# Plain first groups, lagging down products and down results piece by piece in a streaming encoder step

## The chip, the cores and the metric

One core of a Trainium2 chip runs the whole program. TensorE multiplies (PE in the views), ScalarE (ACT), VectorE (DVE) and GpSimd (POOL) work on what it needs and leaves, SyncE (SP) issues most transfers. The metric is device time in microseconds (us), the median of several executions.

## The reference

One step of a one-layer encoder on 16 meta tokens, 1024 prompt frames and 32 frames of a running stream: 1072 tokens of D = 1024 that the kernel treats together. Two feed-forward blocks (D_FF = 2816) stand around a mixer of sparse attention and a recurrence.

```python
def swiglu(x, wg, wu, wd):
    return (jax.nn.silu(x @ wg) * (x @ wu)) @ wd

def ffn_step(h, g, b, wg, wu, wd):
    return layer_norm(ALPHA * h + 0.5 * swiglu(h, wg, wu, wd), g, b)

def mixer_output(h, oa, orec, gates, gn, wa, wb, wo, ln_g, ln_b):
    ...
    mixed = (jax.nn.sigmoid(ga) * (oa @ wa) + jax.nn.sigmoid(gb) * (ob @ wb)) @ wo
    return layer_norm(ALPHA * h + mixed, ln_g, ln_b)
...
        hp = ffn_step(hp, ln1_g[l], ln1_b[l], ffn1_wg[l], ffn1_wu[l], ffn1_wd[l])
        (q, k, v, qi, ki, wi), rec, gates = mixer_inputs(hp, w_in[l], lb_all[l])
        oa = attend_prompt(q, qi, wi, k, v, ki)
        orec, Sp = recur_prompt(*rec)
        hp = mixer_output(hp, oa, orec, gates, g_norm[l], w_a_proj[l], w_b_proj[l], w_out[l], ln2_g[l], ln2_b[l])
        hp = ffn_step(hp, ln3_g[l], ln3_b[l], ffn2_wg[l], ffn2_wu[l], ffn2_wd[l])
```

## The kernel before

**Products.** Every fp32 product is three matmuls of a narrower type: head by head, head by rest and rest by head, where the head of an operand is its rounded copy and the rest what is left (`product3`, L70). Heads of weights are made on ScalarE (`split`, L412), rests on GpSimd (`rest`, L421). Activations are cut into four pieces of 268 tokens, each the width of a matmul.

**Feed-forward block** (`Ffn`, L304; ffn1 in `front`, L756; ffn2 at the end of `back`, L2465). 11 groups of 256 hidden columns. In a group, gate (u = 0) and up (u = 1) are each one 2 by 2 block product by the Strassen-Winograd scheme: seven block products o = 0 to 6 for each half s of the tokens, 14 results of 12 matmuls. Their operands are sums of weight blocks (`add`, VectorE) and of token blocks (`x_sums`, made once in group 0). Between products, results leave their banks as copies on ScalarE (`d0_copy`, `d2_copy`, `u2_copy`) and as sums on VectorE (`c11_sum`, `c22_sum`, `c21_sum`); product 4 waits for the u2 copy, product 5 for the d2 copy. Then silu, the product of gate and up (`prod`), its head (`hid_head`, ScalarE) and its rest (`hid_rest`, VectorE), for the blocks "11", "22", "21", "12", two halves each. Then 32 down results of 6 matmuls (`down`), each added to y by VectorE (`sums`). A group is 2 x 168 + 192 = 528 matmuls. Group 0 has an order of its own for gate (`START`), as its token operands are only then being made.

**Weights.** A group has 18 operands: 0 to 6 for gate, 7 to 13 for up, 14 to 17 for down. They pass through a ring of six slots; a slot comes free when the results that read it are done (`slot_free`). Raw weights arrive by three transfers of 1 MB, of gate, up and down; raw and raw_dn are one place in memory, so SP issues `load_down` (L394) only after the rest of operand 13. ScalarE's order in a group is written out by hand in `act_gate`, `act_up` (L645) and `act_ahead`, VectorE's in `dve_gate`, `dve_up` and `dve_down`.

**Front.** Token rows are loaded and transposed by TensorE (`ld.turn`), with group 0's products in between. After the last group a layer norm (`Norm`, L192: mean and variance on TensorE, centring and scaling on VectorE, squares and shift on ScalarE) runs piece by piece between the down results and the first blocks of the projection h @ w_in (`index_and_project`).

**Back.** The mixers' output: four pairs i of two output tiles; for a pair 8 up results `up(i, x)` (24 matmuls each), which `mix` gates into an operand, and 4 x 8 down results `down(i, n)`, n a piece, added to y by `sums`. 384 matmuls a pair. Raw weights for up and for down have one buffer each, loaded a tile at a time. Then a layer norm and ffn2, whose group 0 starts while that norm goes on.

Of the kernel before, what the change touches and what calls it, by code (L numbers as in the profile page):

```python
# [144 lines left out]
class Load:  # L145
# [3 lines left out]
    def __init__(self, c, dram, banks):  # L149
        self.c, self.dram = c, dram  # L150
        rows = [(c.HID_HI, 4), (c.H_LO + 13824, 5)]
# [4 lines left out]
        self.turned, self.y_done = c.sem("ld_turned"), c.sem("ld_y")  # L156
# [14 lines left out]
    def turn(self, pe, t):  # L171
# [4 lines left out]
        if t >= 2:  # L176
            pe.wait_ge(self.y_done, t - 1)
# [5 lines left out]
    def copies(self, act, t):  # L183
        t0, n = TT[t]
        act.wait_ge(self.turned, t + 1)
        for q in range(2):
            ins = act.activation(self.c.y[:, 4 * q:4 * q + 4, t0:t0 + n],
                                 self.psT[t % 2][q][:].rearrange("p (k t) -> p k t", k=4)[:, :, 0:n], ACT.Copy)
        ins.then_inc(self.y_done, 1)


class Norm:  # L192
# [74 lines left out]

    def heads(self, act, n):
        for q in range(2):
            self.shift(act, n, q)  # L270
            act.wait_ge(self.shifted, KD * n + 4 * q + 4)
            act.activation(self.cols(self.c.h_hi, n, 4 * q, 4 * q + 4), self.cols(self.c.y, n, 4 * q, 4 * q + 4),
                           ACT.Copy).then_inc(self.hi_done, 1)
# [13 lines left out]
    def centre(self, dve, n):  # L287
        dve.wait_ge(self.mean_mm, n + 1)
        for q in range(2):
            y = self.cols(self.c.y, n, 4 * q, 4 * q + 4)  # L290
            dve.tensor_tensor(y, y, self.bank(n).unsqueeze(1).broadcast_to([P, 4, PW]), ALU.subtract).then_inc(self.centred, 1)

    def scale(self, dve, n):
        dve.wait_ge(self.sd_done, n + 1)
        dve.reciprocal(self.rstd[:], self.sd[:]).then_inc(self.rstd_done, 1)
        dve.wait_ge(self.rstd_done, n + 1)
        dve.wait_ge(self.centred, 2 * n + 2)
        dve.wait_ge(self.sq_done, 4 * n + 4)
        for q in range(2):
            y = self.cols(self.c.y, n, 4 * q, 4 * q + 4)  # L300
            dve.tensor_tensor(y, y, self.rstd[:].unsqueeze(1).broadcast_to([P, 4, PW]), ALU.mult).then_inc(self.scaled, 1)


class Ffn:  # L304
# [154 lines left out]
    def x_sums(self, dve, s, ks=range(4)):  # L459
# [3 lines left out]
        for k in ks:  # L463
            if k:
                dve.wait_ge(self.xsum_done, 4 * s + k)
# [2433 lines left out]
```

## Time and profile before

| | us |
|---|---|
| median of three runs (lowest, highest) | 2778.4 (2775.4, 2781.34) |
| the profiled execution | 2786.36 |
| its span, first to last instruction | 2784.7 |
| PE busy in it | 2568.4 (92%) |
| DVE, ACT, POOL busy | 1633.1, 978.3, 786.2 |
| mean granted TensorE clock | 0.963 of full |

The profiled execution is one of its own; times inside it are read against its own span. Busy PE counts matmuls in flight, at whatever clock was granted. A timeline's row has the start, the length, engine, line, operation and count (x), and in brackets the idle time before it with the instruction that released it. A row of windows has start:end, length, the busy time and instructions of PE, PEld (weight loads), DVE, ACT and POOL, the granted TensorE clock (1.00 is full), the share of the DMA engines and GB/s.

### The profile page before, as it was taken

The page shows a single profiled execution, that of the slowest core. Times are in us where ns is not written, and L with a number is a line of the kernel's source. Part 1 is how long each engine was busy: PE and PEld are TensorE (multiplying, and loading weights), DVE is VectorE, ACT ScalarE, POOL GpSimd, SP SyncE. Part 2 cuts the span into 40 slices and gives each one's busy share as a digit, 9 for nine tenths or more (in the row PEclk, how much of TensorE's full clock was granted, in tenths as well). Part 3 has the DMA queues.
Part 4 walks back from the last instruction along what each step waited for, and adds up shares of the span by engine and source line. Part 5 has one row for each costly group of instructions (what it writes and reads, how often), then busy time and mean ns, then how long its engine had stood idle before and what let it go on. Part 6 is the DMA issues. An engine that isn't in the chain of part 4 may idle for free. (4 is left out here: it accounts for less than half of the span.)

```text
span 2784.7 us, 51434 instructions
## 1 busy us (share of the span) xinstructions
PE 2568.4 (92%) x18756; PEld 2497.5 (90%) x18756; DVE 1633.1 (59%) x3541; ACT 978.3 (35%) x1954; POOL 786.2 (28%) x538
## 2 busy tenths in 40 slices
PE   5999999999989999999989886988689999999996
PEld 5999999999978789999978776988689999999995
DVE  4545545555465689999456664565664444554547
ACT  5333333333254552222445563001433333333332
POOL 3433333333311012222112211111143333333333
PEclk7999999999999999999999888999799999999998
DMA  2111111111112012222120004221011111111112
GB/s 94 46 46 45 51 55 45 46 60 45 48 48 74 24 28 72 94 93 87 53 95 2 9 1 141 71 71 39 1 46 46 49 56 45 45 45 45 45 53 86
DMA packets 148286, 149.36 MB, mean 54 GB/s; under 512 B 20753, under 2 KB 135025, under 8 KB 148161
## 3 DMA queue, kind: packets, MB, share of 16 engines
q1 hardware_dynamic: 144704, 134.48, 15.4%
q10 hardware_dynamic: 3456, 13.17, 1.2%
q8 instruction: 83, 1.36, 0.2%
q14 instruction: 43, 0.34, 0.0%
HBM read 123.82 MB, written 23.79 MB: 53 GB/s over the span
## 5 line engine op out<-in xcount | busy, mean ns | idle before, releaser
L504 PE MATMUL ffn_ps<-ffn_xh,ffn_wh 128*128 128x268 f32 x2464 | 712.2, 289 | 42.8 <-DVE ffn_xl L481 20.3
L505 PE MATMUL ffn_ps<-ffn_xl,ffn_wh 128*128 128x268 f32 x2464 | 709.8, 288 | 0.0
L506 PE MATMUL ffn_ps<-ffn_xh,ffn_wl 128*128 128x268 f32 x2464 | 709.7, 288 | 0.0
L423 POOL TENSOR_TENSOR ffn_wl<-ffn_raw,ffn_wh 128x512 fp32r<-128x512 f32 x264 | 348.8, 1340 | 648.7 <-ACT ffn_wh L419 648.7
L504 PEld LDWEIGHTS ffn_ps<-ffn_xh,ffn_wh 128*128 128x128 f32 x2464 | 470.1, 191 | 46.5 <-issue 46.3
L505 PEld LDWEIGHTS ffn_ps<-ffn_xl,ffn_wh 128*128 128x128 f32 x2464 | 469.6, 191 | 0.1
L506 PEld LDWEIGHTS ffn_ps<-ffn_xh,ffn_wl 128*128 128x128 f32 x2464 | 469.4, 190 | 0.0
L72 PE MATMUL ffn_ps<-ffn_hid_hi,ffn_wh 128*128 128x268 f32 x1408 | 407.5, 289 | 28.0 <-DVE ffn_hid_lo L602 20.2
L73 PE MATMUL ffn_ps<-ffn_hid_lo,ffn_wh 128*128 128x268 f32 x1408 | 405.6, 288 | 0.0
L74 PE MATMUL ffn_ps<-ffn_hid_hi,ffn_wl 128*128 128x268 f32 x1408 | 403.7, 287 | 0.0
L72 PE MATMUL ixp_ps<-h_hi,ixp_hi 128*128 128x384 f32 (+1 forms) x1032 | 340.2, 330 | 10.4 <-POOL ixp_lo L1109 3.9
L616 DVE TENSOR_TENSOR y<-y,ffn_ps 128x268 f32<-128x268 f32 x640 | 265.4, 431 | 140.4 <-PE ffn_ps L74 140.0
L73 PE MATMUL ixp_ps<-h_lo,ixp_hi 128*128 128x384 f32 (+1 forms) x1032 | 337.6, 327 | 0.0
L74 PE MATMUL ixp_ps<-h_hi,ixp_lo 128*128 128x384 f32 (+1 forms) x1032 | 336.9, 326 | 0.0
L72 PEld LDWEIGHTS ffn_ps<-ffn_hid_hi,ffn_wh 128*128 128x128 f32 x1408 | 267.1, 190 | 33.4 <-issue 23.8
L74 PEld LDWEIGHTS ffn_ps<-ffn_hid_hi,ffn_wl 128*128 128x128 f32 x1408 | 267.8, 190 | 0.0
L73 PEld LDWEIGHTS ffn_ps<-ffn_hid_lo,ffn_wh 128*128 128x128 f32 x1408 | 266.5, 189 | 0.2
L1109 POOL TENSOR_TENSOR ixp_lo<-ixp_raw,ixp_hi 128x1024 fp32r<-128x1024 f32 x43 | 112.5, 2618 | 513.1 <-ACT ixp_hi L1104 513.1
L419 ACT ACTIVATE ffn_wh<-ffn_raw 128x512 fp32r<-128x512 f32 x264 | 154.1, 624 | 247.2 <-DVE ffn_raw L440 120.1
L72 PEld LDWEIGHTS ixp_ps<-h_hi,ixp_hi 128*128 128x128 f32 x1032 | 195.9, 190 | 11.5 <-issue 7.1
L73 PEld LDWEIGHTS ixp_ps<-h_lo,ixp_hi 128*128 128x128 f32 x1032 | 196.3, 190 | 0.1
L74 PEld LDWEIGHTS ixp_ps<-h_hi,ixp_lo 128*128 128x128 f32 x1032 | 195.9, 190 | 0.0
(318 smaller groups left out, 4304.2 us busy)
## 6 DMA issues: line engine op xcount, KB each, us to landing
ffn_raw<-in_ffn_wg SPq DMA_DIRECT2D x22, 1024.0 KB, 5.1
ffn_raw<-in_ffn_wu SPq DMA_DIRECT2D x22, 1024.0 KB, 5.2
ffn_raw_dn<-in_ffn_wd SPq DMA_DIRECT2D x22, 1024.0 KB, 4.8
ixp_raw<-in_w_in SPq DMA_DIRECT2D x39, 512.0 KB, 3.6
spill<-y ACTq DMA_DIRECT2D x24, 536.0 KB, 2.7
mo_sig<-spill SPq DMA_DIRECT2D x64, 134.0 KB, 3.1
y_spill<-y SPq DMA_DIRECT2D x4, 1072.0 KB, 5.3
y<-y_spill SPq DMA_DIRECT2D x4, 1072.0 KB, 9.1
```

Of the source, the lines that this page charges most:

```text
L72: pe.matmul(out, w_hi, x_hi, start=first, stop=False)
L73: pe.matmul(out, w_hi, x_lo, start=False, stop=False)
L74: return pe.matmul(out, w_lo, x_hi, start=False, stop=last)
L419: act.activation(self.operand(self.w_hi, idx), self.source(idx), ACT.Copy).then_inc(self.whi_done, 1)
L423: pool.tensor_tensor(self.operand(self.w_lo, idx), self.source(idx), self.operand(self.w_hi, idx).bitcast(F32), ALU.subtract).then_inc(sel ...
L504: pe.matmul(out, hi[:, k, :], x_hi[:, k, :], start=k == 0 and o in (0, 1, 2), stop=False, skip_group_check=True)
L505: pe.matmul(out, hi[:, k, :], x_lo[:, k, :], start=False, stop=False, skip_group_check=True)
L506: mm = pe.matmul(out, lo[:, k, :], x_hi[:, k, :], start=False, stop=k == 3, skip_group_check=True)
L616: dve.tensor_tensor(y, y, self.ps[x % 4][:, 0:w], ALU.add).then_inc(self.y_done, 1)
L1109: pool.tensor_tensor(self.lo[b], self.raw[:, n % 2], self.hi[b].bitcast(F32), ALU.subtract).then_inc(self.lo_done, 1)
```

## The change

Group 0 of both feed-forward blocks is computed plainly: 16 results of 24 matmuls for gate and up together, 384 matmuls instead of 336, from 12 operands instead of 18, with no sums of blocks; token operands for the later groups are made meanwhile. In every group, `DOWN` goes piece by piece (0, 2, 1, 3), eight outputs each, which read all four down weights; `act_up` has the splits of the down weights earlier, the rests of block "21" follow each product, and the sums of the next group's gate weights go to the last down results. In the mixers' output the up results run ahead and the down results lag; the raw weights alternate between two buffers for up and down together; two of the rests of the output's operands go to GpSimd; the norm's last pieces stand between the first plain results of ffn2. At the end of the first feed-forward block, variance goes one result earlier, and deviation, shift and heads are moved with it.

```diff
-    START = [(0, 0), (1, 0), (2, 0), (3, 0), (4, 0), (5, 0), (0, 1), (1, 1), (2, 1), (3, 1), (6, 0), (4, 1), (5, 1), (6, 1)]
     SLOTS, OPERANDS, RESULTS = 6, 18, 60
+    FEWER_OPERANDS, FEWER_RESULTS = 6, 12
+    BUFFER = {1: 0, 0: 2, 5: 4, 6: 6, 2: 8, 4: 10, 3: 12}
+    PLAIN = {(0, 0): 1, (1, 0): 0, (0, 1): 5, (1, 1): 6}
+    SUMMED = [2, 4, 3, 5]
     BLOCKS = {"11": (0, 0), "22": (1, 1), "21": (1, 0), "12": (0, 1)}
     HIDDEN = [(b, s) for b in ("11", "22", "21", "12") for s in range(2)]
-    DOWN = [(2 * q + o, 2 * s + t) for q in range(4) for t in range(2) for o in range(2) for s in range(2)]
+    DOWN = [(o, p) for p in (0, 2, 1, 3) for o in range(KD)]
     DOWN_LAST = [(o, p) for p in range(NP) for o in range(KD)]
...
+    def plain_source(self, idx):
+        if idx >= 8:
+            return self.raw_dn[:, :, 256 * (idx - 8):256 * (idx - 7)]
+        j, half = divmod(idx % 4, 2)
+        return self.raw[:, 4 * half:4 * half + 4, j * P:(j + 1) * P]
+    def plain_split(self, act, idx):
+        if idx < 4:
+            act.wait_ge(self.first_in[idx // 2], 16)
+        else:
+            act.wait_ge(self.raw_in, 16 * (idx // 4))
+        if idx >= self.SLOTS:
+            act.wait_ge(self.mm, 7 if idx < 8 else 8 if idx < 10 else 15)
+        act.activation(self.operand(self.w_hi, idx, idx >= 8), self.plain_source(idx), ACT.Copy).then_inc(self.whi_done, 1)
+    def plain_split_rest(self, pool, idx):
+        pool.wait_ge(self.whi_done, idx + 1)
+        pool.tensor_tensor(self.operand(self.w_lo, idx, idx >= 8), self.plain_source(idx),
+                           self.operand(self.w_hi, idx, idx >= 8).bitcast(F32), ALU.subtract).then_inc(self.wlo_done, 1)
...
+    def plain_heads(self, act, piece):
+        for half in range(2):
+            act.activation(self.plain_operand(self.x_hi, piece, half), self.tokens(half, piece), ACT.Copy).then_inc(self.plain_hi, 1)
+    def plain_rests(self, dve, piece):
+        for half in range(2):
+            dve.wait_ge(self.plain_hi, 2 * piece + half + 1)
+            dve.tensor_tensor(self.plain_operand(self.x_lo, piece, half), self.tokens(half, piece),
+                              self.plain_operand(self.x_hi, piece, half).bitcast(F32), ALU.subtract).then_inc(self.plain_lo, 1)
+    def plain(self, pe, u, x):
+        piece, j = divmod(x, 2)
+        if u == 0 and j == 0:
+            pe.wait_ge(self.plain_lo, 2 * piece + 2)
+        if piece == 0:
+            pe.wait_ge(self.wlo_done, 4 * u + 2 * j + 2)
+        if x >= 4:
+            pe.wait_ge((self.silu_done, self.prod_done)[u], x - 3)
+        out = self.ps[4 * u + x % 4][:, 0:PW]
+        for half in range(2):
+            idx = 4 * u + 2 * j + half
+            hi, lo = self.operand(self.w_hi, idx), self.operand(self.w_lo, idx)
+            x_hi, x_lo = self.plain_operand(self.x_hi, piece, half), self.plain_operand(self.x_lo, piece, half)
+            for k in range(4):
+                mm = product3(pe, out, hi[:, k, :], lo[:, k, :], x_hi[:, k, :], x_lo[:, k, :], half + k == 0, half == 1 and k == 3)
+        mm.then_inc(self.mm, 1)
...
         self.split(act, i, 13)
         self.hid_head(act, i, "11", 0)
         self.hid_head(act, i, "11", 1)
+        self.split(act, i, 14)
         self.d2_copy(act, i, 1, 0)
         self.d2_copy(act, i, 1, 1)
+        self.split(act, i, 15)
         self.u2_copy(act, i, 1, 0)
         self.u2_copy(act, i, 1, 1)
-        self.split(act, i, 14)
-        self.split(act, i, 15)
+        self.split(act, i, 16)
         self.hid_head(act, i, "22", 0)
+        self.split(act, i, 17)
         self.hid_head(act, i, "22", 1)
-        self.split(act, i, 16)
-        self.split(act, i, 17)
         self.hid_head(act, i, "21", 0)
...
+    def act_start_up(self, act):
+        for x in range(4):
+            self.plain_hid_head(act, x)
+            if x < 2:
+                self.plain_split(act, 8 + x)
+        self.x_head(act, 0, 3)
+        for x in range(4, 8):
+            self.plain_hid_head(act, x)
+            if x >= 6:
+                self.plain_split(act, 4 + x)
+        self.x_head(act, 1, 3)
         self.act_ahead(act, 1)
...
     def pool_start(self, pool):
-        self.x_rest(pool, 0, 5)
-        self.x_rest(pool, 0, 6)
-        self.rest(pool, 0, 6)
-        for o in range(4, 7):
-            self.x_rest(pool, 1, o)
-        for idx in range(7, self.OPERANDS):
-            self.rest(pool, 0, idx)
+        for idx in range(4, 10):
+            self.plain_split_rest(pool, idx)
+        self.x_rest(pool, 0, 2)
+        self.x_rest(pool, 0, 3)
+        for idx in range(10, 12):
+            self.plain_split_rest(pool, idx)
+        self.x_rest(pool, 1, 2)
+        self.x_rest(pool, 1, 3)
...
+    def dve_start_up(self, dve):
+        for x in range(8):
+            self.plain_prod(dve, x)
+            if x >= 1:
+                self.plain_hid_rest(dve, x - 1)
+            if x == 3:
+                self.x_sums(dve, 0, [3])
+        self.plain_hid_rest(dve, 7)
+        self.x_sums(dve, 1, [3])
         self.dve_down(dve, 0)
     def dve_up(self, dve, i):
...
                 if part:
                     part(dve, i, 1, s)
                 self.prod(dve, i, b, s)
-            for s in range(2):
-                self.hid_rest(dve, i, b, s)
+                if b == "21":
+                    self.hid_rest(dve, i, b, s)
+            if b != "21":
+                for s in range(2):
+                    self.hid_rest(dve, i, b, s)
     def dve_down(self, dve, i):
         for x in range(32):
             self.sums(dve, i, x, self.DOWN)
-            if x == 15:
-                self.add(dve, i + 1, 0, 0)
-                self.add(dve, i + 1, 0, 1)
-            if x == 23:
-                self.add(dve, i + 1, 0, 2)
-                self.add(dve, i + 1, 0, 3)
+            if x >= 27 and x < 31:
+                self.add(dve, i + 1, 0, x - 27)
...
+        for x in range(8):
+            f.plain(pe, 0, x)
+            if x < 3:
+                ld.turn(pe, 2 * x + 3)
+                ld.turn(pe, 2 * x + 4)
+        ld.copied(pe, 9)
+        for x in range(8):
+            f.plain(pe, 1, x)
...
+            if x in (14, 22, 30):
+                norm.variance(pe, x // 8 - 1)
             f.down(pe, L, x, f.DOWN_LAST)
-            if x in (15, 23):
-                norm.variance(pe, x // 8 - 1)
...
+            n, at = (x - 9) // 8, (x - 9) % 8
+            if n >= 0:
+                if at < 2:
+                    norm.centre(dve, n, at)
+                elif at == 5:
+                    norm.invert(dve, n)
+                elif at > 5 and n < 2:
+                    norm.scale(dve, n, at - 6)
+            if x == 18:
+                norm.rests(dve, 0)
...
+    WEIGHTS = [("up", 1)] + [x for t in range(0, KD, 2) for x in (("dn", t), ("dn", t + 1), ("up", t + 2), ("up", t + 3))][:-2]
+    ORDER = {x: n for n, x in enumerate(WEIGHTS)}
+    def weight_in(eng, kind, t):
+        n = ORDER[kind, t]
+        eng.wait_ge(raw_in[n % 2], sum(32 if k == "up" else 16 for k, _ in WEIGHTS[n % 2:n + 1:2]))
+        return raw[n % 2]
...
+    def operand_rest(eng, n, g):
+        t0, w = PIECES[n]
+        eng.wait_ge(x_hi_done, 2 * n + g + 1)
+        if g == 1:
+            eng.wait_ge(x_lo_done[1], n)
+        eng.tensor_tensor(x_lo[:, g, :, t0:t0 + w], outs[g][:, :, t0:t0 + w],
+                          x_hi[:, g, :, t0:t0 + w].bitcast(F32), ALU.subtract).then_inc(x_lo_done[g], 1)
...
+        for n in (2, 3):
+            if n == 3:
+                pool.wait_ge(x_lo_done[0], 1)
+            operand_rest(pool, n, 1)
...
+        for x in range(6):
+            up(0, x)
+        down(0, 0)
+        down(0, 1)
         for i in range(PAIRS - 1):
-            up(i, 0)
-            for n in range(NP):
-                up(i, 2 * n + 1)
-                if n + 1 < NP:
-                    up(i, 2 * n + 2)
-                down(i, n)
+            if i:
+                for n in range(2):
+                    down(i, n)
+                    up(i, 2 * n + 4)
+                    if n == 0:
+                        up(i, 5)
+            else:
+                up(i, 6)
+            up(i, 7)
+            down(i, 2)
+            up(i + 1, 0)
+            down(i, 3)
+            for x in range(1, 4):
+                up(i + 1, x)
         i = PAIRS - 1
-        up(i, 0)
-        up(i, 1)
-        up(i, 2)
         down(i, 0)
-        for n in range(NP):
-            if n + 1 < NP:
-                up(i, 2 * n + 3)
+        for n in range(2):
+            up(i, 2 * n + 4)
             pe.wait_ge(y_done, DOWNS * i + KD * (n + 1))
             norm.mean(pe, n)
-            if n + 2 < NP:
-                up(i, 2 * n + 4)
-            if n + 1 < NP:
-                down(i, n + 1)
-                norm.variance(pe, n)
-        for x, (o, s) in enumerate(f.START):
-            f.product(pe, 0, 0, o, s)
-            if x == 3:
-                norm.variance(pe, NP - 1)
-        f.pe_up(pe, 0, 1)
+            up(i, 2 * n + 5)
+            down(i, n + 1)
+            norm.variance(pe, n)
+        pe.wait_ge(y_done, DOWNS * i + KD * 3)
+        norm.mean(pe, 2)
+        pe.wait_ge(mul_done, 2 * UPS * PAIRS)
+        f.plain(pe, 0, 0)
+        down(i, 3)
+        f.plain(pe, 0, 1)
+        norm.variance(pe, 2)
+        pe.wait_ge(y_done, DOWNS * PAIRS)
+        norm.mean(pe, 3)
+        f.plain(pe, 0, 2)
+        norm.variance(pe, 3)
+        for x in range(3, 8):
+            f.plain(pe, 0, x)
+        for x in range(8):
+            f.plain(pe, 1, x)
...
+        mix(0, 0)
+        operand_rest(dve, 2, 0)
+        mix(0, 1)
+        operand_rest(dve, 3, 0)
+        mix(0, 2)
+        mix(0, 3)
+            sums(i, 0)
+            mix(i, 4)
+            mix(i, 5)
+            sums(i, 1)
+            mix(i, 6)
+            mix(i, 7)
+            sums(i, 2)
+            mix(i + 1, 0)
+            sums(i, 3)
+            for x in range(1, 4):
+                mix(i + 1, x)
...
```

## Rows read from the trace of the kernel before

**Rows 1.** The page, first line

```profile
span 2784.7 us, 51434 instructions
```

**Rows 2.** Windows of the stages

```profile
16.75:94.20 77.45, 57.63 (x384) 55.57 (x384) 45.67 (x45) 36.60 (x66) 38.32 (x21) 0.83 0.09 29
755.52:869.01 113.49, 105.66 (x608) 98.22 (x608) 56.42 (x65) 47.41 (x79) 11.49 (x4) 0.95 0.19 58
1702.77:1732.06 29.29, 11.78 (x73) 11.54 (x73) 15.40 (x22) 9.10 (x9) 7.06 (x3) 0.67 0.96 285
1812.11:1866.67 54.56, 48.29 (x386) 47.65 (x385) 32.28 (x72) 4.25 (x4) 9.47 (x4) 1.00 0.27 80
1897.24:2062.38 165.14, 129.06 (x777) 118.44 (x777) 98.66 (x128) 64.06 (x112) 38.71 (x23) 0.87 0.06 20
2394.63:2460.80 66.17, 65.36 (x529) 65.14 (x529) 33.45 (x68) 21.36 (x46) 24.13 (x18) 1.00 0.14 48
```

**Rows 3.** Waits of PE: us in total, times, longest us

```profile
PE ffn_ps L72 <- POOL mo_dn_lo L2631: 24.4, 4, 17.5
PE ffn_ps L504 <- DVE ffn_xl L481: 20.3, 5, 6.8
PE ffn_ps L72 <- DVE ffn_hid_lo L602: 20.2, 22, 2.9
```

**Rows 4.** Timeline of POOL, a steady group

```profile
2377.12 4.18 POOL L423 TENSOR_TENSOR ffn_wl<-ffn_raw,ffn_wh 128x512 fp32r<-128x512 f32 x3 [1.67 <-ACT ffn_wh L419]
```

**Rows 5.** Timeline of SP's queue, the same group

```profile
2381.48 0.37 SPq L395 DMA_DIRECT2D ffn_raw_dn<-in_ffn_wd  x1
```

**Rows 6.** Timeline of ACT, the same group

```profile
2380.20 0.43 ACT L598 ACTIVATE ffn_hid_hi<-ffn_up 128x268 fp32r<-128x268 f32 x1 [1.02 <-DVE ffn_up L594]
2380.56 0.39 ACT L557 ACTIVATE ffn_up<-ffn_ps 128x268 f32<-128x268 f32 x1
...
2386.34 1.16 ACT L419 ACTIVATE ffn_wh<-ffn_raw_dn 128x512 fp32r<-128x512 f32 x2 [0.96 <-DMA ffn_raw_dn<-in_ffn_wd]
```

**Rows 7.** Timeline of PE, first down matmul of the same group

```profile
2394.63 0.39 PE L72 MATMUL ffn_ps<-ffn_hid_hi,ffn_wh 128*128 128x268 f32 x1 [0.81 <-DVE ffn_hid_lo L602]
```

**Rows 8.** Timeline of PE, two other waits

```profile
1788.24 0.39 PE L72 MATMUL ffn_ps<-mo_mix_hi,mo_dn_hi 128*128 128x268 f32 x1 [2.33 <-POOL mo_dn_lo L2631]
...
2062.38 0.39 PE L72 MATMUL ffn_ps<-ffn_hid_hi,ffn_wh 128*128 128x268 f32 x1 [2.91 <-DVE ffn_hid_lo L602]
```

**Rows 9.** Windows behind these two waits

```profile
2063.50:2067.00 3.50, 3.50 (x19) 3.50 (x18) 2.00 (x6) 0.56 (x2) 0.00 (x0) 0.52 0.79 268
1788.24:1794.27 6.03, 6.03 (x48) 6.03 (x49) 4.02 (x10) 0.00 (x0) 0.00 (x0) 1.00 0.54 178
```

**Rows 10.** Timeline of DVE, hidden rests of the steady group

```profile
2388.84 2.98 DVE L602 TENSOR_TENSOR ffn_hid_lo<-ffn_up,ffn_hid_hi 128x268 fp32r<-128x268 f32 x2
...
2395.92 0.79 DVE L602 TENSOR_TENSOR ffn_hid_lo<-ffn_up,ffn_hid_hi 128x268 fp32r<-128x268 f32 x2 [0.15 <-ACT ffn_hid_hi L598]
```

**Rows 11.** Timeline of DVE, a sum of weights, an addition to y

```profile
2407.24 0.69 DVE L433 TENSOR_TENSOR ffn_ws<-ffn_raw 128x512 f32<-128x512 f32 x1
...
2418.66 0.43 DVE L616 TENSOR_TENSOR y<-y,ffn_ps 128x268 f32<-128x268 f32 x1 [0.21 <-PE ffn_ps L74]
```

**Rows 12.** The chain that ended last: a mean of the norm

```profile
1906.52 3.61 PE ffn_ps L227 x16
```

**Rows 13.** Timeline of DVE, mixers' output, two casts

```profile
1756.14 0.30 DVE L2747 CAST mo_mix_hi<-mo_pa 128x268 fp32r<-128x268 f32 x1
...
1759.11 2.35 DVE L2747 CAST mo_mix_hi<-mo_pa 128x268 fp32r<-128x268 f32 x1
```

**Rows 14.** Groups, 1897 to 2062: busy, mean ns | idle before

```profile
L291 DVE TENSOR_TENSOR y<-y,ffn_ps 128x1072 f32<-128x1072 f32 x8 | 9.8, 1265 | 1.5 <-PE ffn_ps L227 1.5
...
L295 DVE RECIPROCAL ln_rstd<-ln_sd 128x268 f32<-128x268 f32 x4 | 7.3, 1823 | 9.9 <-ACT ln_sd L259 9.9
...
L259 ACT ACT_TABLE_LOAD x1 | 1.3, 1283 | 1.5 <-PE ffn_ps L236 1.5
```

More of the change, by code:

```diff
@@ L767, in _ @@
             ld.load(sp, t)
-        f.load_up(sp, 0, 0)
+        for j in range(2):
+            f.load_first(sp, j)
         for t in range(3, 9):
@@ L775, in _ @@
         ld.identity(pool)
-        for idx in range(6):
-            f.rest(pool, 0, idx)
-        pool.wait_ge(ld.turned, 9)
+        for idx in range(4):
+            f.plain_split_rest(pool, idx)
         f.pool_start(pool)
@@ L2528, in _ @@
                 norm.load(sp, dram)
+            for n in range(2 * t + 3, min(2 * t + 7, len(WEIGHTS))):
+                load(n)
         sp.wait_ge(up_lo_done, KD - 1)
         sp.wait_ge(dn_lo_done, KD)
-        f.load_up(sp, 0, 0)
+        for j in range(2):
+            f.load_first(sp, j)
         f.loads(sp)
@@ new lines, in _ @@
+        norm.shift(act, 3, 1)
+        act.wait_ge(norm.shifted, 4 * KD)
+        f.plain_heads(act, 3)
+        f.plain_split(act, 4)
+        f.plain_split(act, 5)
+        f.plain_silu(act, 4)
+        f.plain_silu(act, 5)
+        for k in range(3):
+            f.x_head(act, 0, k)
+        f.plain_silu(act, 6)
+        f.plain_split(act, 6)
+        f.plain_split(act, 7)
+        f.plain_silu(act, 7)
+        for k in range(3):
+            f.x_head(act, 1, k)
+        f.act_start_up(act)
@@ L2642, in _ @@
                 ln.constants(pool)
-        for idx in range(6):
-            f.rest(pool, 0, idx)
+        for idx in range(4):
+            f.plain_split_rest(pool, idx)
         f.pool_start(pool)
@@ L2776, in _ @@
[L2776 to L2788 removed]
+                operand_rest(dve, n, g)
+        mix(0, 0)
+        operand_rest(dve, 2, 0)
@@ new lines, in _ @@
+        norm.centre(dve, 2, 1)
+        sums(i, 3)
+        f.plain_rests(dve, 1)
+        norm.invert(dve, 2)
+        norm.scale(dve, 2, 0)
+        norm.scale(dve, 2, 1)
+        norm.centre(dve, 3, 0)
+        norm.centre(dve, 3, 1)
+        f.plain_rests(dve, 2)
+        norm.invert(dve, 3)
+        norm.scale(dve, 3, 0)
+        norm.scale(dve, 3, 1)
+        dve.wait_ge(norm.shifted, 2 * KD)
+        f.x_sums(dve, 0, range(3))
+        f.plain_rests(dve, 3)
+        dve.wait_ge(norm.shifted, 4 * KD)
@@ L2834, in _ @@
+        f.x_sums(dve, 1, range(3))
+        for s in range(2):
+            for k in range(2):
+                f.x_rest(dve, s, k)
+        f.dve_start_up(dve)
         f.dve_middle(dve)
```

621 lines of the change are left out of this document (284 added, 337 removed).

## The prediction

> **What bounds the kernel now.** I read the profiled execution first: 2786.4 us with a span of 2784.7 us [rows 1]; the median of the three runs shown is 2778.4, so every sum below is made at the profiled scale and moved down by 8.0 us at its end. Then the windows by stage [rows 2]: the reader is to see that in a group of the loop (66.17 us) TensorE is busy for 65.36, at a granted clock of 1.00, and that it isn't so in three other places: the start of the first FFN (57.63 of 77.45, clock 0.83), the start of the mixers' output (11.78 of 29.29) and the stretch from the end of that output to the first down result of the second FFN (129.06 of 165.14, clock 0.87). Third, TensorE's waits [rows 3]: three releasers matter, the down weight of the mixers' output (17.5 us in one piece), the operands of the first blocks (20.3 in 5) and the last hidden block of each group (20.2 in 22). So the kernel is bound by TensorE in the loops and by chains of other engines at the starts. A group has 528 matmuls of 268 columns; 65.36 / 528 = 0.1238 us each at full clock.
>
> **Part 1: DOWN piece by piece, in 20 groups (1 to 10 of both FFNs).** The eight outputs of a piece need all four down weights within 48 matmuls (5.9 us), so act_up now has split 14 ahead of the d2 copies and split 15 ahead of the u2 copies. In today's trace this is the order of a group: splits 11 to 13 run on ScalarE and GpSimd makes their rests from 2377.12 to 2381.30 [rows 4]; only then, as raw and raw_dn are one buffer, does SP issue the down weights, at 2381.48 [rows 5]; split 14 starts at 2386.34, when ScalarE, through with its copies, has waited 0.96 for that transfer [rows 6]. The loads and their triggers stay. The change puts split 14 behind hid heads 11, the second of which ends at 2380.63 [rows 6]. ScalarE then waits from there to 2386.34 with d2, d2, split 15, u2, u2 and hid heads 22 queued behind it. Split 14 and split 15 (1.16 for the two), between them two d2 copies at a pitch of 0.36 (2380.20 to 2380.56), and the first u2 copy (0.40) end at 2386.34 + 1.16 + 0.72 + 0.40 = 2388.6, some 0.1 less where neighbours overlap: 2388.5. Who waits: product 4, which goes on in the bank only after u2 is copied from it. Products 4 to 6 are the 72 matmuls ahead of the group's down results, so without a wait product 4 starts at 2394.63 - 0.81 - 72 x 0.1238 = 2384.9 [rows 7]. Stall: **3.6**.
>
> What the stall does to the clock: after one of 2.91 us the granted clock of a window is 0.52, its lower level of 1.2 GHz, and 19 matmuls take 3.50 us where 19 x 0.1238 = 2.35; after one of 2.33 it stays 1.00 [rows 8, 9]. 3.6 is on the far side, so I charge the 1.15 and, for the low matmuls on either side of that window, an estimate of 0.35: **1.5** (bounds 0 and 1.6).
>
> What goes: the wait of 0.81 for the last hidden rest at the group's boundary [rows 7], since later arrivals of TensorE leave the hidden work time: **-0.81**. (The hidden rests take 0.79 a pair when free and 2.98 beside a rest of GpSimd [rows 10]; they are now spread, behind each product.)
>
> What moves: the four sums of the next group's gate weights go from results 15 and 23 to 27 to 30, and down slots come free at results 54 to 60, not 36 on. A sum takes 0.69, a y addition 0.43 [rows 11], and the last result's y addition is what product 0 of the next group waits for. Run freely, a sum and a y addition take 1.12 for each result of 6 x 0.1238 = 0.74, so after four of them VectorE is 1.5 late; product 0's first half needs only the addition two results back, its second half comes 12 matmuls (1.5) later, and some 0.2 is left. Held by a rest of GpSimd (4.18 / 3 = 1.39 each [rows 4]) it is about 1.1. Taken **0.7**, nearer the held row, since the next group's rests run just there. The Trainium skill ("SBUF — State Buffer", Who interferes with whom) says that a VectorE operation with two SBUF inputs and a GpSimd one that reads SBUF take turns, the later one fully blocked; by it the term would be 1.1 and the time about 8 us more, by the free row 0.2 and 10 us less. The hidden rests above agree with it.
>
> Sum: 3.6 + 1.5 - 0.81 + 0.7 = 5.0; x 20 = **+100** (bounds 3.0 x 20 = 60 and 5.5 x 20 = 110).
>
> **Part 2: from the mixers' output to the second FFN's first down result.** Today 1702.77 to 2062.38 = 359.6 us [rows 2, 8]. Work after the change: 1536 matmuls of the output, 190.2; eight means and variances at 3.6 [rows 12], 28.8; group 0 plain, 384 instead of 336, 47.5. Sum 266.5. Waits that I leave in it, each an estimate:
> - the low clock at the start, 11.78 - 73 x 0.1238 = 2.7 [rows 2];
> - the first down results. Today's wait is 17.5 after three up results [rows 3]; three more cover 72 x 0.1238 = 8.9 and the down weights come first in the loads: between 0 and 8.6, taken 4.7, the middle and a little;
> - three pairs, each of which loses 54.56 - 47.5 = 7.1 today [rows 2]; lagging down results cover the y and mix waits, but a cast of VectorE beside GpSimd's weight rests takes 2.35, not 0.30 [rows 13]: between 0 and 7.1, taken 1.6 each, 4.8;
> - the last pair, its norm and plain 0 to 6. The chain of a piece goes through VectorE's centring, 1.27 each half, the reciprocal of 1.82 and a table load of 1.28 [rows 14]; two banks, this chain and a clock that falls once: taken 14, between 7 and 30.
>
> Together 26.2: 292.7 us, **-67** (ends: waits of 9.7 give -83, of 62 give -31).
>
> **Part 3: start of the first FFN.** 77.45 today [rows 2]. New: 384 matmuls 47.5, 48 transposes at the window's mean of 57.63 / 384 = 0.150, 7.2; low clock as in part 2, 2.7; up weights 6 and 7, whose slots come free at the seventh result and which stand behind the token heads on ScalarE: a split of 0.58, two rests of 1.39 [rows 4, 6] and an estimate of 1.8 for the heads, four of 0.43, 5.2. 62.6 us, **-15** (waits from 0 to 12: -20 to -8).
>
> **Part 4: end of the first FFN and the projection's first blocks.** 105.66 of 113.49 us are busy [rows 2], so at most 7.8 is there. Variance turns an earlier place, the scale a later one: **0**, +-6. The cover is the 12 projection blocks; were a norm turn late, a turn of 3.6 would stand bare.
>
> Sum: 100 - 67 - 15 = +18: 2786.4 + 18 - 8.0 = **2796**.
>
> **Rivals.**
> *Faster: the stall costs less than the starts give.* The starts give 82; 82 / 20 = 4.1 a group decides. If the clock holds after 3.6 us and the sums run free, a group costs 3.6 - 0.81 + 0.2 = 3.0, 60 in all: net -22, **2756**. For it: the window with clock 1.00 after 2.33 [rows 8, 9]. Against: the one at 2.91.
> *Nobody is held.* If the down weights were there when split 14 comes up, or copies could pass it, part 1 is about nothing and 82 stay: some **2696**. Against: 2381.48 for the issue and a landing near 2386.3 [rows 5, 6]; nothing in the change issues earlier. The Trainium skill ("PSUM — Partial Sum Buffer", Engine vs sequencer instructions) calls ScalarE's queue a strict FIFO, which takes the second way out; no row here shows one instruction passing another.
> *The starts give little.* If each last-section chain stays serial (waits of 37 more than taken, the upper bound of part 2), the starts give 82 - 37 = 45: +55, **2833**. For it: the section's norm today, 9.9 us of waits before four reciprocals [rows 14]. Against: lagging results do give it cover.
> *No change to be measured*: gains and stalls meet within 5.6 us (0.2%, about what a measurement of this kernel can tell from no change).
>
> **Chances.** Forecast 0.52 (own range 2784 to 2822), faster rival 0.18, nobody held 0.05, little from the starts 0.15, no change 0.10. Faster: the two rivals, 0.23; same 0.10; slower 0.67. The range from 2750 to 2835 leaves out nobody held, the lower edge of the faster rival and the upper half of the starts' rival, some 0.17.
>
> **What would show it.** In the changed trace TensorE's wait before product 4 of each up stage, released by a ScalarE copy of up, 20 times near 3.6, with split 14 the work just before those copies and its releaser the transfer; a window at about half clock behind it; the wait for hidden rests gone from the loop; a period near 71. First down result of the second FFN some 67 us earlier after the output's first matmul; group 0 of the first FFN done 62.6 us after its first product. Wrong if the clock stays at 1.00, if product 4 waits less than 2.5 us, or if the 360 us of part 2 don't shrink by at least 50.

## The result and the profile after

The changed kernel takes 2810.8 us (median of four runs, 2803.8 to 2814.6) where the kernel before takes 2776.9: slower by 33.9 us, ratio 1.0119, 95% interval 1.0093 to 1.0146. The forecast was 2796, slower by 18.

Marks in the traces divide the program: first product, first down result of group 0 and of group 10 of each feed-forward block, first up product of the mixers' output, end. Times between them in us, read from the timelines of TensorE; the last two columns are the same two kernels profiled a second time:

| between | before | after | difference | before again | after again |
|---|---|---|---|---|---|
| first product, down results of group 0 | 77.45 | 62.25 | -15.2 | 76.92 | 62.42 |
| ten groups of the first block | 661.32 | 717.22 | +55.9 | 661.43 | 715.62 |
| to the mixers' output | 947.25 | 941.28 | -6.0 | 950.49 | 937.37 |
| to the down results of ffn2's group 0 | 359.61 | 298.72 | -60.9 | 354.27 | 298.75 |
| ten groups of the second block | 662.88 | 713.19 | +50.3 | 661.27 | 713.12 |
| to the end | 59.44 | 59.36 | -0.1 | 59.36 | 59.27 |

The two starts give back 76 (70 in the second pair of profiles), the twenty groups take 106 in both pairs. The first product itself comes 0.8 later (17.58 against 16.75). First line of the page after:

```profile
span 2809.6 us, 51579 instructions
```

Its two starts in windows (columns as in [rows 2]); they answer to the first, and to the third to fifth, of those rows:

```profile
17.58:79.83 62.25, 56.85 (x433) 56.41 (x433) 35.51 (x36) 27.15 (x42) 17.46 (x10) 0.93 0.11 35
1738.33:2037.05 298.72, 276.91 (x2049) 267.84 (x2050) 204.47 (x345) 80.70 (x118) 64.15 (x33) 0.98 0.26 81
...
2384.21:2394.71 10.50, 10.50 (x72) 10.50 (x73) 5.54 (x11) 2.69 (x7) 3.73 (x3) 0.84 0.21 63
2394.71:2466.18 71.47, 67.17 (x530) 66.77 (x529) 32.65 (x68) 20.90 (x47) 23.38 (x18) 0.98 0.13 44
```

The fourth row is a steady group: 71.47 where [rows 2] have 66.17. The third is what comes behind the wait of a group: 72 matmuls in 10.50 at a mean clock of 0.84, where 72 x 0.1238 = 8.91. TensorE's waits after (us in total, times, longest):

```profile
PE ffn_ps L608 <- ACT ffn_up L673: 73.7, 20, 5.4
...
PE ffn_ps L608 <- DVE y L728: 13.2, 18, 0.7
```

Line 608 is a block product, 673 the u2 copy: 20 waits, 3.68 on the mean. The wait for hidden rests [rows 3] is no longer in the list. ScalarE in a group, the answer to [rows 6], and the same product on TensorE:

```profile
2375.87 0.43 ACT L710 ACTIVATE ffn_hid_hi<-ffn_up 128x268 fp32r<-128x268 f32 x1 [1.02 <-DVE ffn_up L706]
2382.07 0.63 ACT L452 ACTIVATE ffn_wh<-ffn_raw_dn 128x512 fp32r<-128x512 f32 x1 [5.77 <-DMA ffn_raw_dn<-in_ffn_wd]
2382.60 0.66 ACT L669 ACTIVATE ffn_up<-ffn_ps 128x268 f32<-128x268 f32 x2
2383.15 0.63 ACT L452 ACTIVATE ffn_wh<-ffn_raw_dn 128x512 fp32r<-128x512 f32 x1
2383.67 0.68 ACT L673 ACTIVATE ffn_up<-ffn_ps 128x268 f32<-128x268 f32 x2
```

```profile
2384.21 0.36 PE L608 MATMUL ffn_ps<-ffn_xh,ffn_wh 128*128 128x268 f32 x1 [3.59 <-ACT ffn_up L673]
```

The reader is to see ScalarE idle for 5.77 with copies ready behind the split, and the copies run in one burst once it has passed. The load itself is issued as before, behind the rest of operand 13 (2377.16). At the group's end the last sums run into a rest of GpSimd; VectorE, then GpSimd:

```profile
2417.10 0.69 DVE L490 TENSOR_TENSOR ffn_raw<-ffn_raw 128x512 f32<-128x512 f32 x1
...
2418.04 1.46 DVE L493 TENSOR_TENSOR ffn_raw<-ffn_raw 128x512 f32<-128x512 f32 x1
2419.43 0.42 DVE L728 TENSOR_TENSOR y<-y,ffn_ps 128x268 f32<-128x268 f32 x1
```

```profile
2417.66 1.30 POOL L456 TENSOR_TENSOR ffn_wl<-ffn_ws,ffn_wh 128x512 fp32r<-128x512 f32 x1 [17.72 <-ACT ffn_wh L452]
```

The sum at 2418.04 takes 1.46 beside the rest that runs to 2418.96; one that is free takes 0.69. The y addition behind it is late, and TensorE waits 0.74 for it at 2420.85.

### The profile page after: what moved, and what is told of

Its sections match the earlier page's. It is cut to its first block and busy times, and to the rows that moved or that the text cites. A ratio compares the mean times of both kernels' runs of the same rounds, so it can differ in the third digit from the quotient of the medians.

```text
span 2809.6 us, 51579 instructions
## 1 busy us (share of the span) xinstructions
PE 2586.6 (92%) x18852; PEld 2520.2 (90%) x18852; DVE 1603.3 (57%) x3514; ACT 954.7 (34%) x1915; POOL 755.2 (27%) x526
## 3 DMA queue, kind: packets, MB, share of 16 engines
q1 hardware_dynamic: 146784, 134.48, 15.2%
## 5 line engine op out<-in xcount | busy, mean ns | idle before, releaser
L608 PE MATMUL ffn_ps<-ffn_xh,ffn_wh 128*128 128x268 f32 x2240 | 657.1, 293 | 88.1 <-ACT ffn_up L673 73.7
L609 PE MATMUL ffn_ps<-ffn_xl,ffn_wh 128*128 128x268 f32 x2240 | 653.1, 292 | 0.0
L610 PE MATMUL ffn_ps<-ffn_xh,ffn_wl 128*128 128x268 f32 x2240 | 652.8, 291 | 0.0
L608 PEld LDWEIGHTS ffn_ps<-ffn_xh,ffn_wh 128*128 128x128 f32 x2240 | 435.3, 194 | 96.2 <-POOL ffn_wl L456 77.4
L609 PEld LDWEIGHTS ffn_ps<-ffn_xl,ffn_wh 128*128 128x128 f32 x2240 | 435.0, 194 | 0.0
L610 PEld LDWEIGHTS ffn_ps<-ffn_xh,ffn_wl 128*128 128x128 f32 x2240 | 434.7, 194 | 0.0
L456 POOL TENSOR_TENSOR ffn_wl<-ffn_raw,ffn_wh 128x512 fp32r<-128x512 f32 x240 | 311.9, 1326 | 392.5 <-ACT ffn_wh L452 392.5
L1958 DVE TENSOR_SCALAR_CACHE_REDUCE ix_scratch<-score,ix_trial 128x272 bf16<-128x272 f32 (+1 forms) x248 | 192.8, 843 | 1.1
```

Of the source, the lines that this page charges most:

```text
L456: pool.tensor_tensor(self.operand(self.w_lo, idx, idx >= 14), self.source(idx), self.operand(self.w_hi, idx, idx >= 14).bitcast(F32), ALU. ...
L608: pe.matmul(out, hi[:, k, :], x_hi[:, k, :], start=k == 0 and o in (0, 1, 2), stop=False, skip_group_check=True)
L609: pe.matmul(out, hi[:, k, :], x_lo[:, k, :], start=False, stop=False, skip_group_check=True)
L610: mm = pe.matmul(out, lo[:, k, :], x_hi[:, k, :], start=False, stop=k == 3, skip_group_check=True)
L1958: dve.tensor_scalar(eq[0:rows, n % 2, 0:s.shape[1]], s, trial[0:rows, n:n + 1].bitcast(F32), float(TOPK - k), ALU.is_ge, ALU.add, accum_ou ...
```

## Experiments

**Splits back.** `act_up` as before the change, the rest of the change kept.

```diff
-        self.split(act, i, 14)
         self.d2_copy(act, i, 1, 0)
         self.d2_copy(act, i, 1, 1)
-        self.split(act, i, 15)
         self.u2_copy(act, i, 1, 0)
         self.u2_copy(act, i, 1, 1)
-        self.split(act, i, 16)
+        self.split(act, i, 14)
+        self.split(act, i, 15)
         self.hid_head(act, i, "22", 0)
-        self.split(act, i, 17)
         self.hid_head(act, i, "22", 1)
+        self.split(act, i, 16)
+        self.split(act, i, 17)
```

> The changed kernel with ScalarE's order in the up stage as it was before: splits 14 and 15 behind the u2 copies, 16 and 17 behind the hidden heads of block 22. Everything else of the change stays. Theory (ScalarE is held at split 14 by the late transfer, TensorE stands 3.6 us before product 4 and then runs at the lower clock): the wait before product 4 is gone, a group takes 71.48 - 3.59 - 1.59 = 66.3 us, 20 groups give back 104: 2811 - 104 = about 2707 us, some 2.5% under the kernel before. Rival (the early splits are needed, since the first piece reads all four down weights in 5.9 us): the wait moves to the first down results, a group takes 69 us or more, the time is over 2760.

2734.9 us, ratio to the kernel before 0.985 (0.9818 to 0.9882); 67.65 us a group. The wait before product 4 and its low clock are gone, so the splits' place was the loss. But 1.35 a group more is left than expected, in two new waits of TensorE, one of some 0.5 for a y addition at the fifth down result and one of 0.4 to 0.6 for a hidden rest at the first:

```profile
PE ffn_ps L72 <- DVE y L728: 12.0, 21, 2.0
...
PE ffn_ps L72 <- DVE ffn_hid_lo L714: 9.9, 20, 0.6
```

VectorE and GpSimd of that kernel just before a group's down results:

```profile
2393.24 1.56 DVE L706 TENSOR_TENSOR ffn_up<-ffn_gate,ffn_up 128x268 f32<-128x268 f32 x1
...
2397.73 1.16 DVE L706 TENSOR_TENSOR ffn_up<-ffn_gate,ffn_up 128x268 f32<-128x268 f32 x1 [0.21 <-DVE ffn_up L685]
```

```profile
2393.21 2.74 POOL L456 TENSOR_TENSOR ffn_wl<-ffn_raw_dn,ffn_wh 128x512 fp32r<-128x512 f32 x2 [5.66 <-ACT ffn_wh L452]
2397.31 2.72 POOL L456 TENSOR_TENSOR ffn_wl<-ffn_raw_dn,ffn_wh 128x512 fp32r<-128x512 f32 x2 [1.35 <-ACT ffn_wh L452]
```

Products of gate and up that take 0.44 when free take 1.56 and 1.16 while GpSimd makes the late rests. The rival (weights too late for the first piece) is half right: something does move to the first down results, but the weights aren't what is late, and it is 1.35 us, not 3 or more.

**A place of its own for half the down weights.** ScalarE's order as in the change; `load_down_a` brings columns 0 to 511 of a group's down weights into the new place, `load_down_b` the others into raw_dn.

```diff
+        self.raw_dn_a = at(c.NORM + 1024, "raw_dn_a", [P, 2, 512])
...
             self.load_up(sp, i, 0)
+            self.load_down_a(sp, i)
...
-            self.load_down(sp, i)
+            self.load_down_b(sp, i)
...
-        act.wait_ge(self.raw_in, (i * 3 + min(idx // 7, 2)) * 16)
+        if idx in (14, 15):
+            act.wait_ge(self.dn_a_in, i * 16)
+        else:
+            act.wait_ge(self.raw_in, (i * 3 + min(idx // 7, 2)) * 16)
```

> The changed kernel with its order on ScalarE untouched, but the first half of a group's down weights (operands 14 and 15) gets a place of its own in memory and is loaded with the gate weights, so that split 14 has nothing to wait for; the second half comes as before. Theory (the transfer's arrival makes the wait, not the place of the splits): no wait before product 4, full clock, 66.3 us a group, about 2707 us. Rival (the splits themselves or what they do to the other engines delay the copies): product 4 still waits, a group stays above 69 us, the time above 2760.

2714.2 us, ratio 0.9779 (0.9723 to 0.9835); 66.12 us a group. ScalarE in a group:

```profile
2308.72 0.43 ACT L722 ACTIVATE ffn_hid_hi<-ffn_up 128x268 fp32r<-128x268 f32 x1 [1.02 <-DVE ffn_up L718]
2309.05 0.62 ACT L464 ACTIVATE ffn_wh<-ffn_raw_dn_a 128x512 fp32r<-128x512 f32 x1
2309.57 0.38 ACT L681 ACTIVATE ffn_up<-ffn_ps 128x268 f32<-128x268 f32 x1
```

Split 14 follows the hidden head at once, in the place where it waited 5.77. The arrival of the weights, not the order, made the stall: the same order costs nothing when they are there. This run also has none of the two new waits of the run before, since the rests of operands 14 and 15 are done before the late products; the y wait of 0.73 is its only loss in a group.

**Split 14 between the u2 copies**, 15 behind them.

```diff
-        self.split(act, i, 14)
         self.d2_copy(act, i, 1, 0)
         self.d2_copy(act, i, 1, 1)
-        self.split(act, i, 15)
         self.u2_copy(act, i, 1, 0)
+        self.split(act, i, 14)
         self.u2_copy(act, i, 1, 1)
+        self.split(act, i, 15)
```

> The changed kernel with split 14 between the two u2 copies and split 15 behind them. Theory: split 14 still starts with the landing, 0.53 later the second copy of 0.40, so the second half of product 4 is late by 2386.34 + 0.93 - (2384.85 + 1.49) = 0.9 us (times of the group read before); a wait of that length leaves the clock at 1.00: 66.3 + 0.9 = 67.2 us a group, about 2725 us. Rival (any wait at this place brings the lower clock): 1.6 more a group, 68.8, about 2757.

2765.4 us, ratio 0.9944 (0.9913 to 0.9976); 68.4 us a group. The waits on the u2 copy are 0.72 to 1.27 (one, in group 10 of the first block, is 3.0), as worked out, and the clock holds behind all 19 short ones. One of these waits and the window behind it:

```profile
2425.77 0.39 PE L608 MATMUL ffn_ps<-ffn_xh,ffn_wh 128*128 128x268 f32 x1 [0.76 <-ACT ffn_up L673]
```

```profile
2425.77:2433.49 7.72, 7.66 (x60) 7.45 (x61) 6.44 (x9) 2.90 (x6) 5.37 (x4) 1.00 0.12 33
```

So the rival's 68.8 looks met, but not by its cause. The group that starts at 2296.85 takes 68.41, 3.3 more than 528 matmuls at 0.1233, the distance of their starts where nothing waits (65.11 / 528 in the last version below). The starts of its matmuls put this loss at four places: 1.0 at product 0 and 0.75 at the fifth down result (y additions, as in the first run), 1.14 at product 4, 0.39 at the next group's first down result (a hidden rest). The idle times listed there are 0.73, 0.48, 0.88 and 0.13, so each wait costs 0.26 or 0.27 more than its idle time. The two places that the theory did not have make the 1.2 over 67.2.

**Split 14 before both u2 copies**, behind d2.

```diff
-        self.split(act, i, 14)
         self.d2_copy(act, i, 1, 0)
         self.d2_copy(act, i, 1, 1)
-        self.split(act, i, 15)
+        self.split(act, i, 14)
         self.u2_copy(act, i, 1, 0)
         self.u2_copy(act, i, 1, 1)
+        self.split(act, i, 15)
```

> The changed kernel with split 14 behind the d2 copies and ahead of both u2 copies. Theory: product 4 is late by 2386.34 + 0.93 - 2384.85 = 2.4 us. The trace of before has the clock at 1.00 after 2.33 and at 0.52 after 2.91, so if the wait alone decides, the clock holds: 66.3 + 2.4 = 68.7 us a group, about 2755 us. If the clock falls here too: 70.3 us, about 2787. Rival (d2 copies behind split 14 are what hurts): with d2 ahead of it nothing is left, 66.3 and 2707.

2788.2 us, ratio 1.0038 (1.0014 to 1.0063), at the upper number of the theory; but its groups, 69.9 on the mean, lie between 68.7 and 70.3, and the middle stage of this profile (2807.4 us) is 964, 23 longer than the changed kernel's. But for group 10 of the first block, groups take 68.7 to 69.3 or 70.6 to 70.8: the wait is 2.33 to 2.75 in 19 of 20, and the clock falls behind some of them. Two of them, with the windows of the 72 matmuls behind them:

```profile
2107.17 0.36 PE L608 MATMUL ffn_ps<-ffn_xh,ffn_wh 128*128 128x268 f32 x1 [2.38 <-ACT ffn_up L673]
...
2177.86 0.36 PE L608 MATMUL ffn_ps<-ffn_xh,ffn_wh 128*128 128x268 f32 x1 [2.57 <-ACT ffn_up L673]
```

```profile
2107.17:2117.66 10.49, 10.49 (x73) 10.49 (x73) 5.79 (x11) 3.11 (x7) 4.84 (x4) 0.84 0.22 68
2177.86:2186.82 8.96, 8.96 (x73) 8.96 (x73) 6.02 (x11) 2.93 (x7) 4.75 (x4) 1.00 0.16 47
```

The shorter wait lost the clock, the longer one did not. The rival (the d2 copies matter) is out, as 2.33 or more of the wait is left with d2 ahead of split 14.

**The splits alone**, in the kernel before: the first diff in reverse, on `act_up` of the kernel before.

> The kernel before with one thing of the change: the order of splits 14 to 17 in the up stage. DOWN, the starts, the mixers' output and the sums are as before. Theory: product 4 waits 3.6 us in each of groups 0 to 10, the clock falls behind it, the hidden rests lose their 0.8: 66.17 + 3.59 + 1.59 - 0.8 = 70.5 us a group, 22 such groups, some 2777 + 96 = 2873 us. Rival (the piece by piece order is what costs, the splits little): under 68.5 us a group, under 2830.

2889.5 us, ratio 1.0407 (1.0385 to 1.0429): +111. Groups take 71.5, in six of twenty 70.0 to 70.6. Waits:

```profile
PE ffn_ps L504 <- ACT ffn_up L561: 79.5, 22, 4.2
```

22 waits of 3.6 on the mean. This one edit costs more than the whole change does. The expected 2873 was 16 low, and the groups, 71.1 on the mean where 70.5 was expected, make 13 of it: the clock mostly stayed low for longer here (24 matmuls behind the wait take up to 5.5 us, where the changed kernel has mostly 4.6 and full clock 3.05); why is open. Group 0 of the first block pays as expected (82.2 us to its down results, 4.8 more).

**The starts alone**: groups as in the kernel before, plain first groups and lagging down products kept.

```diff
-            self.down(pe, i, x, self.DOWN)
+            self.down(pe, i, x, self.DOWN_STEADY)
...
-            self.sums(dve, i, x, self.DOWN)
-            if x >= 27 and x < 31:
+            first = isinstance(i, int) and i == 0
+            self.sums(dve, i, x, self.DOWN if first else self.DOWN_STEADY)
+            if first and x >= 27 and x < 31:
                 self.add(dve, i + 1, 0, x - 27)
+            if not first and x == 15:
+                self.add(dve, i + 1, 0, 0)
+                self.add(dve, i + 1, 0, 1)
+            if not first and x == 23:
+                self.add(dve, i + 1, 0, 2)
+                self.add(dve, i + 1, 0, 3)
...
-                if b == "21":
-                    self.hid_rest(dve, i, b, s)
-            if b != "21":
-                for s in range(2):
-                    self.hid_rest(dve, i, b, s)
+            for s in range(2):
+                self.hid_rest(dve, i, b, s)
```

(`DOWN_STEADY` is the order of the kernel before; `act_up` and the slots' release are as before the change too)

> The changed kernel with its steady groups as before: the old order of down results, sums of the next group's weights at results 15 and 23, slots free at the old results, splits in the old order, hidden rests behind both products. Plain first groups, lagging down products and the end of the first block stay changed. Theory (the starts give what the traces of before and after show between the same marks: 14.4 at the first, 60.9 at the second, 6.0 between): 66.2 us a group, 2777 - 81 = about 2696 us. Rival (the starts only push waits into the groups behind them): groups 1 of both blocks longer, above 2720.

2720.7 us, ratio 0.9803 (0.9747 to 0.9859): -58, less than the 81 expected. The profiled execution, of 2708.1, has the starts at 63.46 and 298.59 as expected and groups of 66.1, but group 1 of both blocks at 67.42: 2.6 of the rival's. Span against span it is 78.3 shorter than the kernel before, so the 81 hold but for those 2.6. The 58 of the medians lies between executions: the profiled one of the kernel before is 7.6 over the median that stands against this run, and this run's is 12.5 under its own, as two of its four take 2704.4 and 2708.1 at a mean clock of 0.978 and 0.975, and two 2733.2 at 0.967 and 0.966. Where the latter two lost their clock isn't known, as only one of the four has a trace. Five of the 78.3 are the middle stage, which is no gain (below), and the second start of the kernel before is 5.3 shorter in its other profile.

**Splits back and the last sums later.** The first run, and:

```diff
-            if x >= 27 and x < 31:
-                self.add(dve, i + 1, 0, x - 27)
+            for k in {27: [0], 28: [1], 31: [2, 3]}.get(x, []):
+                self.add(dve, i + 1, 0, k)
```

> As the run with the splits back in their old order, and the four sums of the next group's gate weights now behind down results 27, 28, 31 and 31 instead of 27 to 30, so that the last addition to y no longer stands behind a sum that waits for GpSimd. Theory: the wait of 0.7 before the second half of product 0 is gone, 66.3 - 0.9 = 65.4 us a group, 18 groups, about 2691 us. Rival (the sums are then late for operands 3 and 4): a new wait before product 3, no gain, 2707.

2719.4 us, ratio 0.9782 (0.9758 to 0.9805); 66.64 us a group. The gain over the first run, 1.0 a group, is as expected; the level isn't, since it starts from that run's 67.65. The y wait before product 0 is gone from the list.

**Own place and the last sums later.**

> The run with a place of its own for operands 14 and 15, and the sums of the next group's gate weights behind down results 27, 28, 31 and 31 as in the run that moved them. Theory: the one wait left in that run's groups, 0.73 before the second half of product 0, is a y addition behind a sum that GpSimd holds up; without it a group takes its matmuls alone, 528 x 0.1238 = 65.4 us, 18 groups, 13 us under that run: 2714 - 13 = about 2701 us. Rival (the rests of operands 3 and 4 come too late once their sums are later): 66.1 or more, no gain.

2693.8 us, ratio 0.9704 (0.9674 to 0.9733): 3.0% under the kernel before, the best version here. A group:

```profile
2372.34:2437.45 65.11, 65.11 (x530) 65.11 (x529) 33.36 (x69) 20.95 (x46) 23.64 (x18) 1.00 0.14 48
```

TensorE is busy for all of it: 528 matmuls and no wait. The difference to the run with the old sums is 1.0 a group in the profiles and 20 in the medians, 7 more than expected.

**Both kernels profiled again.**

> The kernel before once more, unchanged, for a second trace of it. The first profile was 8 us over the median. Theory (that is spread of the stage between the first block and the mixers' output, which the change leaves alone): groups 66.1, starts 77.4 and 359.6 as before within 1, and the middle stage shorter than 947.2 by some 8. Rival (the starts vary by as much): one of the two starts differs by over 3 us.

2780.2 us; groups 66.1 and the first start as before, but the second start 354.27, 5.3 shorter, and the middle stage 3.2 longer. The theory is wrong: the rival's sentence describes it.

> The changed kernel once more, unchanged. Theory: groups 71.5 with one in twenty near 69.9, starts 62.3 and 298.7 within 1; the middle stage is where executions differ. Rival: the second start differs by over 3 us.

2806.5 us; starts within 0.2, groups 71.2 to 71.8 with two of twenty at 69.8 and 70.0, group 1 of the first block at 73.03. The middle stage is 937.4 here, and 938 to 964 in the eight other experiments; its 6.0 is not a gain of the change.

## Why the prediction was right

**Part 1, +100: measured +106.** The mechanism is shown three ways: put back into the old order the wait goes, with the weights there in time it goes in the new order too, and alone in the kernel before it costs 111. Term by term in a group: stall 3.6, measured 3.59 in the group shown (3.68 on the mean of 20); clock 1.5, measured 10.50 - 8.91 = 1.59 in the group shown, the clock falling in 18 of 20 groups; hidden rest -0.81, gone as said; sums 0.7, measured as a wait of 0.74. Together 5.1 against a difference of 71.47 - 66.17 = 5.3; the 0.2 between them is about what one more wait costs beyond its idle time (0.26, as in the run with split 14 between the u2 copies). The stall was the size forecast because nothing in the change moved the load's issue.

The sums' term stood nearer the held row, and the trace shows the holding itself. The Trainium skill ("SBUF — State Buffer", Who interferes with whom) has the later of two such operations blocked; the trace nearly agrees, 1.46 against 0.69: a sum that waits out the rest and then runs its 0.69 would take 2418.96 - 2418.04 + 0.69 = 1.61.

Not foreseen: in group 10 of the first block the wait is 5.43, as the down weights take 6.7 us to land there instead of 4.8. The norm's parameters are loaded right behind them. The transfers of that stretch (KB each, us to landing):

```profile
ffn_raw_dn<-in_ffn_wd SPq DMA_DIRECT2D x1, 1024.0 KB, 6.7
ln_gamma<-in_ln_g SPq DMA_DIRECT2D x1, 4.0 KB, 5.2
ln_beta<-in_ln_b SPq DMA_DIRECT2D x1, 4.0 KB, 5.7
```

That the two small transfers slow the large one was not tried, and they can't be the whole reason: in the second profile of the same kernel the same load, with both behind it, lands in 5.2, and the wait is 3.85.

The reason given for -0.81 was incomplete. The hidden rests became free not because TensorE came later alone but because the down weights' rests, which hold VectorE, were over by then: with the splits back at their old place and the new order of down results, 0.4 to 0.6 of that wait is there again, and 0.48 behind it; with the place of its own, where these rests are early and TensorE is not late, the wait stays away.

**Part 2, -67: measured -60.9**, or -55.5 against the second profile of before. Work 266.5, so waits were 298.7 - 266.5 = 32.2, not 26.2. The mis-sized term is above all that of the three pairs, 4.8: from 1777.51 to 1911.72 TensorE has 1008 matmuls, 124.8 us, and takes 134.2, so 9.4 is lost. Each of these pairs waits at the fifth down result of its third piece, 2.22, 2.23 and 2.23, and behind one of these waits the clock falls (24 matmuls 0.190 apart instead of 0.124, 1.6). Of the 6.0 in all, 4.6 are these pairs; the first down results give 2.1 more (below), and the last pair with its norm lost 13.4 where 14 was taken. VectorE, GpSimd and TensorE at the second of the three:

```profile
1836.14 1.72 DVE L2891 TENSOR_TENSOR mo_pa<-mo_pa,mo_pb 128x268 f32<-128x268 f32 x1
...
1838.59 1.46 DVE L2914 TENSOR_TENSOR y<-y,ffn_ps 128x268 f32<-128x268 f32 x4
```

```profile
1835.19 2.38 POOL L2754 TENSOR_TENSOR mo_up_lo<-mo_raw,mo_up_hi 128x1024 fp32r<-128x1024 f32 x1 [0.57 <-ACT mo_up_hi L2673]
```

```profile
1839.07 0.59 PE L72 MATMUL ffn_ps<-mo_mix_hi,mo_dn_hi 128*128 128x268 f32 x1 [2.23 <-DVE y L2914]
```

An operation of VectorE is held beside a rest of GpSimd as forecast, here the sum of the two halves, 1.72 instead of 0.44. But the y additions stand behind the mix on VectorE, and with four banks TensorE stands at the fifth down result. The hold is 1.28 us at most of such a wait and not the whole cause: in the first pair's second piece no sum or cast of the mix is held, and the fifth result waits nearly as long.

```profile
1771.30 0.44 DVE L2891 TENSOR_TENSOR mo_pa<-mo_pa,mo_pb 128x268 f32<-128x268 f32 x1
```

```profile
1772.94 0.39 PE L72 MATMUL ffn_ps<-mo_mix_hi,mo_dn_hi 128*128 128x268 f32 x1 [2.02 <-DVE y L2911]
```

What the waits would be without the hold, or with the y additions ahead of the mix, was not run. The low clock at the start cost 2.5 (2.7 taken). The waits up to and with this one are 4.3 (4.7 taken), but the clock falls behind it as well (24 matmuls in 4.58 instead of 2.97, 1.6), which the sum did not have here.

**Part 3, -15: measured -15.2** (62.25 against 62.6). The wait for up weights, 5.2 in the sum, is one of 5.40. That the total came out so close is in part luck: the 48 transposes took 4.9, not 7.2, and behind that wait the clock falls (24 matmuls in 4.44 instead of 2.97, 1.5), which the sum did not have.

**Part 4, 0: measured +1.5 to +3.4**, and no gain. The whole middle stage varies too much to tell, but its first part does not: from the first down result of group 10 to the last matmul of the projection the two profiles of before take 649.1 and 648.8 (646.0 in the run with the splits alone, which has the same end), the two of after 650.5 each, and the other runs with the changed end 650.4 to 652.3. To the thirteenth projection block it is 117.4 and 117.1 against 120.8 and 120.6. From the projection's last matmul to the mixers' output the runs differ by far more, 287 to 314. Two waits for y of before are replaced by shorter ones and a new one at the first projection block, for the rest of the norm's result:

```profile
PE ffn_ps L72 <- DVE y L616: 7.8, 2, 4.5
```

```profile
860.33 0.69 PE L72 MATMUL ixp_ps<-h_hi,ixp_hi 128*128 128x384 f32 x1 [6.55 <-DVE h_lo L297]
```

The first line is of before, the second of after. So the norm is late there, as Part 4 named for the case that it would cost; which of the moved operations makes it late was not run.

**From the profile to the median.** The spans differ by 2809.6 - 2784.7 = 24.9, where the sum had 18: 6 more from part 1, 6 from part 2, 0.8 ahead of the first product, less the 6 of the middle stage. The medians differ by 9 more. The profiled execution of before lay 9.5 over the median of its four runs, that of after (2811.3) only 0.5 over its own, so the 8.0 that the sum took off at its end should not have come off the new time. 6.9 and 7.5 make the 14.8 by which 2796 was low, but for rounding. The net is a small difference of large terms: the parts were off by 6 of 100 and 6 of 67, and the loss came out at 33.9 where 18 was forecast.

The rival that a group costs 3.0 only is out (the clock fell, the sums were held), as is that nobody is held; the starts gave 70 to 76, not 45.

## What to carry to other kernels

Before an instruction that waits for a transfer is moved forward on an engine that takes its list in order, read when the transfer lands and what stands behind: here 5.8 us of ScalarE's idle time became 3.6 of TensorE in 20 groups and 1.6 of its clock in 18 of them, and outweighed 76 us of real gains. Going back to the old order took most of the loss away (2734.9 us); an earlier load of half the data into 4 KB of its own a partition did better (2714.2 us). And small operations of VectorE that are held beside GpSimd, as the sum of 1.46 us here, should not stand ahead of the one that TensorE waits for: moving two sums behind the last addition was worth 1.0 us a group.

## What was not expected of the hardware

Whether TensorE's clock falls isn't settled by the length of the wait alone. Behind 19 waits of 0.72 to 1.27 it never fell; behind 19 of 2.33 to 2.75 (one kernel, the same place of the loop) it fell 9 times, behind one of 2.33 and not behind one of 2.75; behind 19 of 3.39 to 3.83 in the changed kernel it fell 17 times, and two of 3.58 and 3.52 passed at full clock, 2.4 GHz (in its second profile it fell behind 18 of 20, and two of 3.64 and 3.47 passed). In the mixers' output two waits of 2.23 us at the same place of two pairs differ as well: the clock fell behind the one at 1839.07 and held behind the one at 1890.82. A fall to the lower level cost 1.5 us in the groups shown (10.49 against 8.96 for 72 matmuls) and up to 2.4 in the first 24 matmuls of the run with the splits alone (5.5 against 3.05). Executions of one kernel (the starts alone) differ with their mean clock too: 2704 at 0.978 and 2733 at 0.966.
